# Adding the expert result to the residual in the transfer to the output instead of on VectorE

## Chip, cores and metric

The kernel runs on 1 core of one Trainium2 chip. The time is device microseconds of one execution; the figure used is the median of several runs.

## The reference

One layer of a diffusion backbone, for 128 context tokens and 512 latent tokens (640 in all, D = 1024), everything in float32. Cut to what this change touches, it is:

```python
x = x + g1 * mix                                   # after attention and DeltaNet
h = rms_norm(x, norm2_w) * (1.0 + sc2) + sh2
x = x + g2 * hier_moe(h, ...)                      # the layer's output y

def hier_moe(h, ...):                              # top-1 of 4 groups, then top-2 of 8 experts
    hid = silu(h @ w_exp_gate[e]) * (h @ w_exp_up[e])      # for each of 32 experts, D_FF 256
    return sum over the two chosen e of combine[e] * (hid @ w_exp_down[e])
```

## The kernel before

The 640 tokens are T = 5 tiles of P = 128 partitions x 1024 columns. Each engine has one program, written out by hand in order (`@block.sync`, `gpsimd`, `scalar`, `vector`, `tensor`); they meet through semaphores. DMAs are issued from SP, ACT and GpSimd (POOL), each with a queue of its own. After attention and DeltaNet, VectorE (DVE) adds the gated mix to the residual tile `x2` (L1475, L1476), the second norm writes `h2_tok` and GpSimd stores it into `h_scratch` in DRAM (L683). Then comes the routing: DVE picks group and experts, makes the flag `dense` (L1526, semaphore `dense_ready`), and works out lists of rows.

With the flag off, which is the case here, the experts run over TILES = 24 tiles of 128 rows (CAP = 96 rows for each expert). For each tile GpSimd gathers rows of `h_scratch` (L701), PE turns them (L2225), multiplies with the expert's gate and up weights (L2237), DVE multiplies the two halves (L1598), PE turns the product (L2245) and multiplies with the down weights (L2258). ACT and DVE copy the result out of PSUM (L1052, L1591) and GpSimd scatters it into `y_scratch` in DRAM (L708), the first choice of a token into its upper half and the second into its lower half. SP loads the gate and up weights (L533) and ACT the down weights (L1068) of 28 experts while this runs, each when its slot is free.

After the last scatter, SP loads both halves of `y_scratch` back, tile by tile, into the views `y_part(i, 0)` and `y_part(i, 1)` of the ring (L568). For each tile ACT multiplies the first by its weight (L1073, semaphore `weighted`). DVE adds the second times its weight (L1608), multiplies with the gate g2 (L1609), and adds the product to `x2` (L1610, semaphore `y_ready`); SP stores `x2` into the output `y` (L571, semaphore `y_out`) and waits for the five stores at the end. The lines on DVE are:

```python
for i in range(T):
    a, b = y_part(i, 0), y_part(i, 1)
    dve.wait_ge(S["weighted"], i + 1)
    step(v.scalar_tensor_tensor(a, b, wts[:, 2, i, :], a, ALU.mult, ALU.add))
    step(v.tensor_tensor(a, a, gate2_bc[:, c, :], ALU.mult))
    step(v.tensor_tensor(x2[:, i, :], x2[:, i, :], a, ALU.add), "y_ready")
```

`step` lets the engine wait for its own instruction before the next.

Of the kernel before, what the change touches and what calls it, by code (L numbers as in the profile page):

```python
# [10 lines left out]
ALU = mybir.AluOpType  # L11
# [9 lines left out]
T = TOK // P  # L21
# [80 lines left out]
def build(nc, t):  # L102
    with ExitStack() as ctx:
# [212 lines left out]
        for n in ("consts_in", "kv_ctx_in", "b_in", "c_in", "bias_in0", "bias_in1", "vband_in0", "vband_in1",  # L316
                  "silu_c", "mod_mm", "part_ready", "cols_mm", "modcol_ready", "diag_ready", "bc_mm", "bc_done", "ssq_ready", "h_ready", "hT_mod",
                  "hT_mm", "hT_ready", "proj_mm", "squared", "headsum", "headstd", "qk_ready", "qkT_mm",
                  "qkT_ready", "va_ready", "kctxT_mm", "k_out",
                  "score_mm", "max_ready", "exp_done", "prob_ready", "probT_mm", "probT_ready", "pv_mm", "pv_used",  # L320
                  "gate_mm", "part0_ready", "part1_ready", "g_raw", "g_act", "g_ready", "gc_used", "first_io", "first_spread",
                  "cm_mm", "xc_ready", "conv_ready", "ys_ready", "tok_mm", "tok_ready", "sq_ready", "sqsum", "sqstd",
                  "rope_done", "kqT_mm", "kqT_ready", "gram_kept", "solve_io", "solve_back", "state_in", "solved", "spread", "new_kept", "cstates_out", "phase", "pads",
                  "z_mm", "zs_ready", "ob_ready", "obT_mm", "obT_ready",
                  "sig_mm", "merge_mm", "sig_ready", "merged_ready", "mT_mm", "y_out", "mT_ready", "out_mm", "x2_ready",
                  "x_in", "x2_in", "logit_mm", "router_exp_in", "router_exp",
                  "eup_mm", "silu_done", "hid_ready", "hidT_mm", "hidT_ready", "down_mm", "acc_done", "y_ready",
                  
                  "dve_step", "act_step", "pool_step"):
            sem(n)  # L330
# [130 lines left out]
        def _(sp):  # L461
# [73 lines left out]
            def down_in(e):  # L535
                n = e % SLOTS_W
                sp.dma_start(edown[n], t["w_down"][e].rearrange("p (k n) -> p k n", k=2)).then_inc(S[f"w_down_in{n}"], 16)
# [14 lines left out]
            with sp.If(is_dense > 0):  # L552
                for e in range(SLOTS_W, N_EXPERTS):
                    sp.wait_ge(S["down_mm"], T * (e - SLOTS_W + 1))
                    up_in(e)
                    down_in(e)
            with sp.Else():
                for n in range(TILES):
                    for e in range(SLOTS_W, N_EXPERTS):
                        if last_tile(e - SLOTS_W) == n:  # L560
                            sp.wait_ge(S["eup_mm"], n + 1)
                            up_in(e)

                for n in range(3):
                    sp.wait_ge(S[f"expert_out{n}"], 16 * len(range(n, TILES, 3)))
                for i in range(T):
                    for r in range(2):
                        sp.dma_start(y_part(i, r), t["y_scratch"][(r * T + i) * P:(r * T + i + 1) * P, :]).then_inc(y_loaded(i)[0], 16)  # L568
            for i in range(T):
                sp.wait_ge(S["y_ready"], i + 1)  # L570
                sp.dma_start(t["y"][i], x2[:, i, :]).then_inc(S["y_out"], 16)  # L571
            sp.wait_ge(S["y_out"], 16 * T)


# [1 line left out]
        def _(pool):  # L576
# [7 lines left out]
                pool.dma_start(bias[:, u], t["bias"][u].rearrange("p (h k) -> p h k", h=H_A)).then_inc(S[f"bias_in{u}"], 16)  # L584

            pool.wait_ge(S["qk_ready"], T + 1)
            pool.dma_start(t["new_k"], qk_tok[:, T % 2, :]).then_inc(S["k_out"], 16)
            pool.wait_ge(S["va_ready"], 1)
            pool.dma_start(t["new_v"], va0).then_inc(S["k_out"], 16)
            for i in range(1, T):  # L590
                pool.wait_ge(S["va_ready"], i + 1)
                pool.dma_start(t["v_scratch"][i - 1], va_out[:, i % 2, :]).then_inc(S[f"v_scratch{i % 2}"], 16)
# [3 lines left out]
            for m in range(N_CB):  # L596
                if m == 2:
                    pool.wait_ge(S["pv_mm"], 8)
                    pool.wait_ge(S["k_out"], 32)
                    pool.dma_start(rope, t["rope"].rearrange("p (a b c) -> p a b c", a=4, b=2)).then_inc(S["b_in"], 16)  # L600
                if m >= 2:
                    pool.wait_ge(S["pv_mm"], 8 * m)
                for j in range(2):
                    for r in range(4):
                        pool.dma_start(vband[r * BAND_W:(r + 1) * BAND_W, m % 2, j, :],
                                       grid[4 * j + r, BAND_START[m]:BAND_START[m] + BAND_W, :]).then_inc(S[f"vband_in{m % 2}"], 16)
                if m == 3:
                    pool.dma_start(bias[:, 0], t["bias"][2].rearrange("p (h k) -> p h k", h=H_A)).then_inc(S["bias_in0"], 16)
# [84 lines left out]
            with pool.If(is_dense <= 0):  # L693

                pool.wait_ge(S["slots_ready"], 1)
                pool.wait_ge(S["rows_clear"], 1)
                for e in range(TILES + 3):
                    if e < TILES:
                        if e >= 4:
                            pool.wait_ge(S["rowsT_mm"], 2 * (e - 3))  # L700
                        pool.indirect_dma_start(out=rows_in[e % 4], out_offset=None, in_=t["h_scratch"],  # L701
                                                in_offset=bass.IndirectOffsetOnAxis(ap=slots[:, 0, e:e + 1], axis=0),
                                                bounds_check=TOK - 1, oob_is_err=False).then_inc(S[f"rows_in{e % 4}"], 16)
                    if e >= 3:
                        o = e - 3
                        pool.wait_ge(S["acc_done"], o + 1)
                        pool.wait_ge(S["s_out2"], o + 1)
                        pool.indirect_dma_start(out=t["y_scratch"], out_offset=bass.IndirectOffsetOnAxis(ap=slots[:, 1, o:o + 1], axis=0),  # L708
                                                in_=rows_out[o % 3], in_offset=None,
                                                bounds_check=2 * TOK - 1, oob_is_err=False).then_inc(S[f"expert_out{o % 3}"], 16)  # L710


        @block.scalar
# [363 lines left out]
        def _(dve):  # L1077
# [50 lines left out]
            for u in range(2 * T):  # L1128
                hs = headstat[:, u % 2, :]
                dve.wait_ge(S["squared"], u + 1)  # L1130
                step(v.tensor_reduce(hs[:, 0:8], square[:, u % 2, :].rearrange("p (h c) -> p h c", h=H_A), AX_X, ALU.add), "headsum")
                dve.wait_ge(S["headstd"], u + 1)
                step(v.reciprocal(hs[:, 16:24], hs[:, 8:16]))
                if u >= 2:
                    dve.wait_ge(S["qkT_mm"], u - 1)
                if u == T + 2:
                    dve.wait_ge(S["k_out"], 16)
                q = qk_tok[:, u % 2, :].rearrange("p (h c) -> p h c", h=H_A)
                step(v.tensor_tensor(q, banks[u % 4][:, :].rearrange("p (h c) -> p h c", h=H_A),
                                     hs[:, 16:24].unsqueeze(2).to_broadcast([P, H_A, D_HA]), ALU.mult))  # L1140
                w = rows[:, R_QN:R_QN + 64] if u < T else rows[:, R_KN:R_KN + 64]
                step(v.tensor_tensor(q, q, w.unsqueeze(1).to_broadcast([P, H_A, D_HA]), ALU.mult), "qk_ready")
# [30 lines left out]
            def tok_out(c, b, main=7):  # L1173

                dve.wait_ge(S["tok_mm"], c + 1)
                if c == 0:
                    dve.wait_ge(S["k_out"], 32)
                    for n in range(2):
                        dve.wait_ge(S[f"v_scratch{n}"], 32)
                    dve.wait_ge(S["qkT_mm"], 2 * T)  # L1180
                    dve.wait_ge(S["kctxT_mm"], 1)
                step(v.tensor_copy(qkv[:, 0, c * P:(c + 1) * P], banks[b][:, KEYS:HALF]))
                step(v.tensor_copy(qkv[:, 1:T, c * P:(c + 1) * P], banks[main][:, :].rearrange("p (a b) -> p a b", a=4)), "tok_ready")
# [395 lines left out]
            with dve.Else():  # L1579
# [24 lines left out]
                for i in range(T):  # L1604
                    c = min(i, 1)
                    a, b = y_part(i, 0), y_part(i, 1)
                    dve.wait_ge(S["weighted"], i + 1)
                    step(v.scalar_tensor_tensor(a, b, wts[:, 2, i, :], a, ALU.mult, ALU.add))  # L1608
                    step(v.tensor_tensor(a, a, gate2_bc[:, c, :], ALU.mult))  # L1609
                    step(v.tensor_tensor(x2[:, i, :], x2[:, i, :], a, ALU.add), "y_ready")  # L1610


        @block.tensor
# [749 lines left out]
```

## Time and profile before

| what | us |
|---|---|
| median of 3 runs | 1249.64 |
| lowest and highest | 1248.31, 1255.67 |
| the profiled execution, its own time | 1249.9 |
| its span, first to last instruction | 1248.1 |
| what lies around the span | 1.8 |
| PE busy | 1116.6 |
| DVE busy | 448.6 |
| GpSimd busy | 168.5 |

Times of the trace count from the start of the span. The profile shows one execution, and its own time stands 0.3 us above the median. A share of DMA is the mean over the core's 16 DMA engines. "To landing" is from the issue of a DMA to the signal that its data are there.

### The profile page before, as it was taken

The page shows a single profiled execution, that of the slowest core. Times are in us where ns is not written, and L with a number is a line of the kernel's source. Part 1 is how long each engine was busy: PE and PEld are TensorE (multiplying, and loading weights), DVE is VectorE, ACT ScalarE, POOL GpSimd, SP SyncE. Part 2 cuts the span into 40 slices and gives each one's busy share as a digit, 9 for nine tenths or more (in the row PEclk, how much of TensorE's full clock was granted, in tenths as well). Part 3 has the DMA queues.
Part 4 walks back from the last instruction along what each step waited for, and adds up shares of the span by engine and source line. Part 5 has one row for each costly group of instructions (what it writes and reads, how often), then busy time and mean ns, then how long its engine had stood idle before and what let it go on. Part 6 is the DMA issues. An engine that isn't in the chain of part 4 may idle for free.

```text
span 1248.1 us, 15933 instructions
## 1 busy us (share of the span) xinstructions
PE 1116.6 (89%) x6262; PEld 595.0 (48%) x6262; DVE 448.6 (36%) x868; ACT 332.6 (27%) x656; POOL 168.5 (13%) x260
## 2 busy tenths in 40 slices
PE   2699999999998989989999999999469999999990
PEld 1244456666555689986444444444233333333320
DVE  1222126777775755645411101223511111111115
ACT  4112134556553343325220000111211111111111
POOL 0000020011000346751000000000111111111100
PEclk9799999999999899999999999999769999999995
DMA  8802233335110113102021111132438999999926
GB/s 334 370 1 76 93 118 144 143 145 203 68 68 27 40 24 108 25 5 93 23 116 67 68 68 67 68 152 101 169 102 303 374 377 390 391 379 382 374 96 257
DMA packets 44192, 199.99 MB, mean 160 GB/s; under 512 B 18320, under 2 KB 23904, under 8 KB 32080
## 3 DMA queue, kind: packets, MB, share of 16 engines
q1 hardware_dynamic: 28544, 142.56, 29.9%
q10 hardware_dynamic: 4608, 30.18, 6.5%
q0 software_dynamic: 10960, 26.17, 5.8%
q8 instruction: 52, 0.85, 0.3%
q14 instruction: 28, 0.23, 0.1%
HBM read 190.69 MB, written 22.87 MB: 171 GB/s over the span
## 4 chain that ended last, share of the span: by engine, by line
PE 74%; DVE 10%; DMA 8%; ACT 3%; issue 3%; POOL 2%; SPq 0%; DVEq 0%; POOLq 0%; ACTq 0%
PE bank L1672 24%; PE bank L2237 10%; PE bank L1777 7%; PE bank L2258 6%; DMA arena<-h_scratch,arena 4%; PE bank L2094 3%; PE bank L2092 3%; PE bank L2225 2%; PE bank L1936 2%; PE bank L1826 2%; PE bank L1630 1%; PE bank L1946 1%; DMA arena<-in_w_blocks 1%; PE bank L1645 1%; PE bank L1762 1%
## 5 line engine op out<-in xcount | busy, mean ns | idle before, releaser
L1672 PE MATMUL bank<-arena 128*128 128x512 f32 x704 | 309.3, 595 | 4.4 <-DVE arena L1125 3.5
L1672 PEld LDWEIGHTS bank<-arena 128*128 128x128 f32 x704 | 132.3, 190 | 165.7 <-issue 164.6
L2237 PE MATMUL bank<-arena 128*32 128x512 f32 x1536 | 172.1, 599 | 1.3 <-DVE arena L1585 1.3
L1777 PE MATMUL bank<-arena 128*128 128x320 f32 x384 | 119.7, 453 | 0.0
L2237 PEld LDWEIGHTS bank<-arena 128*32 128x32 f32 x1536 | 48.1, 110 | 107.8 <-issue 107.8
L2258 PE MATMUL bank<-arena 128*32 128x512 f32 x768 | 87.4, 595 | 0.8 <-ACT arena L1065 0.8
L1777 PEld LDWEIGHTS bank<-arena 128*128 128x128 f32 x384 | 69.5, 192 | 35.4 <-issue 10.8
L1598 DVE TENSOR_TENSOR arena<-arena,bank 128x256 f32<-128x256 f32 x24 | 10.1, 421 | 175.2 <-ACT arena L1059 175.2
L708 POOL DMA_INDIRECT y_scratch<-arena x24 | 24.4, 1016 | 248.1 <-DVE arena L1591 248.1
L1463 DVE TENSOR_TENSOR arena<-arena,bank 128x512 f32<-128x512 f32 x10 | 6.9, 687 | 135.8 <-PE bank L2094 135.8
L988 ACT ACTIVATE arena<-bank 128x512 f32<-128x512 f32 x20 | 11.9, 597 | 145.3 <-PE bank L1672 145.2
L1059 ACT ACTIVATE arena<-bank 128x256 f32<-128x256 f32 x24 | 9.2, 385 | 146.4 <-PE bank L2237 146.4
L2258 PEld LDWEIGHTS bank<-arena 128*32 128x32 f32 x768 | 22.4, 109 | 48.7 <-issue 47.7
L1170 DVE SCALAR_TENSOR_TENSOR arena<-arena 128x642 f32<-128x642 f32 x48 | 42.6, 888 | 1.7
L629 POOL TENSOR_TENSOR arena<-arena 128x512 f32<-128x512 f32 x30 | 36.9, 1231 | 40.3 <-PE bank L1936 31.9
L1591 DVE COPY arena<-bank 128x512 f32<-128x512 f32 x24 | 16.6, 692 | 71.2 <-PE bank L2258 71.2
L683 POOL DMA_DIRECT2D h_scratch<-arena x5 | 2.7, 534 | 284.3 <-DVE arena L1113 284.3
L1826 PE MATMUL bank<-arena 128*128 128x512 f32 x80 | 39.0, 637 | 1.3 <-ACT arena L846 1.3
L809 ACT ACTIVATE arena<-bank 128x384 f32<-128x384 f32 (+1 forms) x40 | 17.9, 449 | 69.5 <-PE bank L1762 59.8
L1052 ACT ACTIVATE arena<-bank 128x512 f32<-128x512 f32 x24 | 14.3, 598 | 82.7 <-PE bank L2258 82.7
L2092 PE MATMUL bank<-arena 128*128 128x512 f32 x80 | 36.0, 592 | 0.0
L2094 PE MATMUL bank<-arena 128*128 128x512 f32 x80 | 36.0, 591 | 0.0
(297 smaller groups left out, 1478.1 us busy)
## 6 DMA issues: line engine op xcount, KB each, us to landing
arena<-in_w_up SPq DMA_DIRECT2D x32, 2048.0 KB, 15.5
arena<-in_w_blocks SPq DMA_DIRECT2D x27, 2048.0 KB
arena<-in_w_down ACTq DMA_DIRECT2D x28, 1024.0 KB, 8.6
arena<-y_scratch SPq DMA_DIRECT2D x10, 512.0 KB, 9.4
arena<-in_bias POOLq DMA_DIRECT2D x3, 1536.0 KB, 11.4
arena<-in_w_down SPq DMA_DIRECT2D x4, 1024.0 KB, 8.2
arena<-in_x SPq DMA_DIRECT2D x5, 512.0 KB, 9.0
gram_scratch<-arena SPq DMA_DIRECT2D x10, 256.0 KB, 2.5
```

The costliest lines, as they stand in the source:

```text
L629: step(pool.tensor_tensor(mask_of(p, n, d), U["gramT"][p % 2], level_mask[:, d, n - 1, :].unsqueeze(1).to_broadcast([P, H_B, P]), ALU.mult ...
L708: pool.indirect_dma_start(out=t["y_scratch"], out_offset=bass.IndirectOffsetOnAxis(ap=slots[:, 1, o:o + 1], axis=0), in_=rows_out[o % 3], ...
L1170: step(v.scalar_tensor_tensor(y, xc[:, c % 2, j:j + YC], conv_w[:, c, j:j + 1], y, ALU.mult, ALU.add), "conv_ready" if j == CONV_K - 1 els ...
L1672: last = mm(bank, hT[:, k, tok0[i]:tok0[i] + P], w[:, k, :], start=(k == 0), stop=(k == KC - 1))
L1777: last = mm(banks[5 + half][:, 0:HTOK], w[:, k, :], hT[:, k, half * HTOK:(half + 1) * HTOK], start=(k == 0), stop=(k == KC - 1))
L1826: last = mm(banks[4 + i % 2][:, :], hT[:, k, tok0[i]:tok0[i] + P], w[:, k, :], start=(k == 0), stop=(k == KC - 1))
L1936: last = mm(banks[2 * d][:, h * P:(h + 1) * P], mask_of(p, n, d)[:, h], U["inv"][:, h], start=True, stop=True)
L2092: mm(banks[b][:, :], oaT[:, k, tok0[i]:tok0[i] + P], w[:, k, :], start=(k == 0), stop=(k == 3))
L2094: last = mm(banks[b + 1][:, :], obT[:, k, tok0[i]:tok0[i] + P], w[:, 4 + k, :], start=(k == 0), stop=(k == 3))
L2225: last = nc.tensor.transpose(banks[g][:, a * P:(a + 1) * P], rows_in[e % 4][:, k * P:(k + 1) * P], ident)
L2237: last = mm(banks[2 + e % 2][at, :], rowsT[e % 2][:, k, at], eup[expert % SLOTS_W][:, k, :], start=(k == 0), stop=(k == KC - 1))
L2258: last = mm(banks[6 + n][at, :], hidT[:, e % 2, k * P + at.start:k * P + at.stop], edown[expert % SLOTS_W][:, k, n * HALF:(n + 1) * HALF], ...
```

## The change

The residual's part of the output is stored first. On SP, with the flag off, five stores of `x2` into `y` are issued as soon as the flag is read, ahead of the loop that loads the experts' weights. With the flag on they stay at the end. DVE no longer adds to `x2`: L1610 is gone and `y_ready` comes from L1609. GpSimd, after its last scatter, waits for the five stores (`y_out`), then, for each tile, for `y_ready`, and issues a transfer of `y_part(i, 0)` into `y` with `accum_op=ALU.add`, which adds what it brings to what lies in DRAM. At the end GpSimd waits for these five. For that its semaphore `k_out`, used for two earlier stores, is renamed `pool_out` in all places.

```diff
@@ SP
                     sp.wait_ge(S["down_mm"], T * (e - SLOTS_W + 1))
                     up_in(e)
                     down_in(e)
+                for i in range(T):
+                    sp.wait_ge(S["y_ready"], i + 1)
+                    sp.dma_start(t["y"][i], x2[:, i, :]).then_inc(S["y_out"], 16)
             with sp.Else():
+                for i in range(T):
+                    sp.dma_start(t["y"][i], x2[:, i, :]).then_inc(S["y_out"], 16)
                 for n in range(TILES):
                     for e in range(SLOTS_W, N_EXPERTS):
                         if last_tile(e - SLOTS_W) == n:
...
                 for i in range(T):
                     for r in range(2):
                         sp.dma_start(y_part(i, r), t["y_scratch"][(r * T + i) * P:(r * T + i + 1) * P, :]).then_inc(y_loaded(i)[0], 16)
-            for i in range(T):
-                sp.wait_ge(S["y_ready"], i + 1)
-                sp.dma_start(t["y"][i], x2[:, i, :]).then_inc(S["y_out"], 16)
             sp.wait_ge(S["y_out"], 16 * T)
@@ GpSimd
-            pool.dma_start(t["new_k"], qk_tok[:, T % 2, :]).then_inc(S["k_out"], 16)
+            pool.dma_start(t["new_k"], qk_tok[:, T % 2, :]).then_inc(S["pool_out"], 16)
             pool.wait_ge(S["va_ready"], 1)
-            pool.dma_start(t["new_v"], va0).then_inc(S["k_out"], 16)
+            pool.dma_start(t["new_v"], va0).then_inc(S["pool_out"], 16)
...
                                                 bounds_check=2 * TOK - 1, oob_is_err=False).then_inc(S[f"expert_out{o % 3}"], 16)
+                pool.wait_ge(S["y_out"], 16 * T)
+                for i in range(T):
+                    pool.wait_ge(S["y_ready"], i + 1)
+                    pool.dma_start(t["y"][i], y_part(i, 0), accum_op=ALU.add).then_inc(S["pool_out"], 16)
+                pool.wait_ge(S["pool_out"], 32 + 16 * T)
@@ DVE
                     step(v.scalar_tensor_tensor(a, b, wts[:, 2, i, :], a, ALU.mult, ALU.add))
-                    step(v.tensor_tensor(a, a, gate2_bc[:, c, :], ALU.mult))
-                    step(v.tensor_tensor(x2[:, i, :], x2[:, i, :], a, ALU.add), "y_ready")
+                    step(v.tensor_tensor(a, a, gate2_bc[:, c, :], ALU.mult), "y_ready")
```

## Rows read from the trace of the kernel before

**Rows 1.** Page, part 1: busy us (share of span), instructions.

```profile
PE 1116.6 (89%) x6262; PEld 595.0 (48%) x6262; DVE 448.6 (36%) x868; ACT 332.6 (27%) x656; POOL 168.5 (13%) x260
```

**Rows 2.** The chain that ended last, its end: start us, us, what.

```profile
1216.93 2.61 DMA y_scratch<-arena
...
1225.88 1.30 DVE arena L1608
...
1227.20 1.24 DVE arena L1609
...
1243.83 1.23 DVE arena L1610
```

**Rows 3.** Groups by line, stretch 1218 to 1249: busy us, mean ns, idle before.

```profile
L1608 DVE SCALAR_TENSOR_TENSOR arena<-arena 128x1024 f32<-128x1024 f32 x5 | 6.4, 1285 | 9.9 <-ACT arena L1073 9.8
L1609 DVE TENSOR_TENSOR arena<-arena 128x1024 f32<-128x1024 f32 x5 | 6.1, 1226 | 0.2
L1610 DVE TENSOR_TENSOR arena<-arena 128x1024 f32<-128x1024 f32 x5 | 6.1, 1226 | 0.2
```

**Rows 4.** Timeline of the tail: the last two ACT operations.

```profile
1232.32 1.15 ACT L1073 ACTIVATE arena<-arena 128x1024 f32<-128x1024 f32 x1 [1.44 <-DMA arena<-y_scratch]
...
1235.19 1.15 ACT L1073 ACTIVATE arena<-arena 128x1024 f32<-128x1024 f32 x1 [1.72 <-DMA arena<-y_scratch]
```

**Rows 5.** Tail, stretches: length, busy by engine, TensorE clock, DMA share, GB/s.

```profile
1224.00:1226.00 2.00, 0.00 (x0) 0.00 (x0) 0.12 (x1) 1.15 (x1) 0.00 (x0) 0.50 1.04 424
1234.00:1236.00 2.00, 0.00 (x0) 0.00 (x0) 1.97 (x2) 0.81 (x1) 0.00 (x0) 0.50 1.02 414
1240.00:1242.00 2.00, 0.00 (x0) 0.00 (x0) 1.97 (x2) 0.00 (x0) 0.00 (x0) 0.50 0.02 4
```

**Rows 6.** Line L551 on SP: durations in ns, first and last start.

```profile
L551 SPq TENSOR_LOAD <-arena x1: 478/478/478, 902.0 to 902.0; - x1
```

**Rows 7.** Two stretches of 1 us after the h_scratch store of 848.39.

```profile
849.00:850.00 1.00, 1.00 (x3) 0.38 (x2) 0.00 (x0) 0.00 (x0) 0.00 (x0) 1.00 0.53 221
850.00:851.00 1.00, 1.00 (x4) 0.42 (x3) 0.00 (x0) 0.00 (x0) 0.00 (x0) 1.00 0.73 303
```

**Rows 8.** One stretch of 19 us of the routing.

```profile
895.00:914.00 19.00, 7.54 (x32) 7.19 (x32) 9.02 (x29) 1.25 (x2) 0.03 (x1) 0.50 0.00 0
```

**Rows 9.** The chain that ended last, where the experts start.

```profile
913.97 4.19 DMA arena<-h_scratch,arena
...
921.05 9.06 PE bank L2237 x64
```

**Rows 10.** Timeline around the h_scratch stores on GpSimd's queue.

```profile
848.39 0.53 POOL L683 DMA_DIRECT2D h_scratch<-arena  x1 [13.22 <-DVE arena L1113]
...
878.92 1.23 DVE L1113 TENSOR_TENSOR arena<-arena 128x1024 f32<-128x1024 f32 x1
...
880.44 0.53 POOL L683 DMA_DIRECT2D h_scratch<-arena  x1 [2.25 <-DVE arena L1113]
```

**Rows 11.** DMA issues, 846 to 856 us: times, KB each, median us to landing.

```profile
h_scratch<-arena POOLq DMA_DIRECT2D x1, 512.0 KB, 2.9
```

**Rows 12.** Tile out_y, the five L571 on SP's queue: issue to landing.

```profile
L571 SPq DMA_DIRECT2D out_y<-arena x5: 332/333/338, 1229.7 to 1245.1; - x5
...
DMA to landing us min/median/max: 2.6/2.6/6.6
```

**Rows 13.** One stretch of 8 us, the x tiles loading on GpSimd's queue.

```profile
584.00:592.00 8.00, 8.00 (x20) 3.43 (x19) 5.79 (x10) 6.10 (x9) 1.86 (x4) 1.00 0.96 346
```

**Rows 14.** Line L678, the five x tiles on GpSimd's queue: issue to landing.

```profile
DMA to landing us min/median/max: 4.0/6.4/7.9
```

**Rows 15.** DMA queues, 876 to 892 us: packets, MB, engines share; landing us.

```profile
q1 hardware_dynamic: 255, 3.65, 58.9%
q0 software_dynamic: 288, 1.05, 16.0%
...
h_scratch<-arena POOLq DMA_DIRECT2D x2, 512.0 KB, 10.0
```

More of the change, by code:

```diff
@@ L318, in build @@
                   "hT_mm", "hT_ready", "proj_mm", "squared", "headsum", "headstd", "qk_ready", "qkT_mm",
-                  "qkT_ready", "va_ready", "kctxT_mm", "k_out",
+                  "qkT_ready", "va_ready", "kctxT_mm", "pool_out",
                   "score_mm", "max_ready", "exp_done", "prob_ready", "probT_mm", "probT_ready", "pv_mm", "pv_used",
@@ L598, in _ @@
                     pool.wait_ge(S["pv_mm"], 8)
-                    pool.wait_ge(S["k_out"], 32)
+                    pool.wait_ge(S["pool_out"], 32)
                     pool.dma_start(rope, t["rope"].rearrange("p (a b c) -> p a b c", a=4, b=2)).then_inc(S["b_in"], 16)
@@ L1136, in _ @@
                 if u == T + 2:
-                    dve.wait_ge(S["k_out"], 16)
+                    dve.wait_ge(S["pool_out"], 16)
                 q = qk_tok[:, u % 2, :].rearrange("p (h c) -> p h c", h=H_A)
@@ L1176, in tok_out @@
                 if c == 0:
-                    dve.wait_ge(S["k_out"], 32)
+                    dve.wait_ge(S["pool_out"], 32)
                     for n in range(2):
```

## The prediction

> **What bounds the kernel now.** I read the views from the whole to the edit. The head of the page [rows 1] gives the scale: PE is busy for 89% of the span and DVE for 36%, so an operation of DVE counts only where PE isn't running. The chain that ended last, read at its end [rows 2], shows such a place. The last scatter of expert rows lands at 1219.54 us (1216.93 + 2.61), the first reload of y_scratch follows, then one ACT multiply, and from 1225.88 to 1245.06 DVE alone: five tiles of three operations, L1608, L1609 and L1610, back to back. The groups of that stretch [rows 3] give 1285, 1226 and 1226 ns for one. So the tail from 1219.5 to 1248.1 has three possible bounds: the reloads, DVE, and the last store. The timeline [rows 4] shows when the reloads let go: the fifth L1073 on ACT starts at 1235.19, 2.87 us after the fourth (the others are some 2.6 us apart). The stretches of 2 us [rows 5] show why not faster: the 16 DMA engines are full (shares of 1.04 and 1.02, 424 and 414 GB/s) while the reloads run, and idle between the stores later. DVE is the bound after 1236 only because it needs some 3.84 us for each tile where the reloads need 2.6.
>
> **Part 1, what leaves DVE.** Five L1610 leave, each 1.24 us and a gap of 0.02 in the chain: 5 x 1.26 = 6.3 us. L1609 and L1608 stay: 1.30 + 0.02 + 1.24 = 2.56 us of work for each tile. With that pace DVE would start tile 4 at 1225.88 + 4 x 2.58 = 1236.2; ACT has tile 4 ready at 1235.19 + 1.15 = 1236.34. So the reloads and ACT are late next, by a hair, and DVE would end at 1236.34 + 0.1 + 2.56 = 1239.0 where it now ends at 1245.06: 6.06 us earlier, if the reloads keep their times.
>
> **Part 2, the residual's five stores leave the end for the time of dense_ready.** SP reads the dense flag at 902.0 and needs 0.48 us for it [rows 6]; it would then issue five stores of 512 KB. One such store occupies the 16 engines for 1.26 us: the one on GpSimd's queue at 848.39 shows shares of 0.53 and 0.73 in two stretches of 1 us [rows 7], and nothing around them; so five need 6.3 us and are through by about 911. In that time the engines are idle (share 0.00 from 895 to 914) [rows 8], and the first gather of rows, which is on the chain with 4.19 us, is issued at 913.97 [rows 9]. SP's next weights wait for the first product of L2237, which ends at 930.1 (921.05 + 9.06). Cost: nothing; idle DMA engines hide it. If that cover were gone (the stores 3 us late or more), the gathers would meet them, and at most the whole 6.3 us would fall on the chain. Nothing is queued behind the stores on SP in that stretch, and the x2 tile that they read has been complete since the last L1476, which precedes the routing.
>
> **Part 3, the accumulating transfers.** GpSimd waits for y_out (long reached), then for y_ready tile by tile, and issues five transfers; nothing else is queued on it behind the last scatter, so its waits hold up nobody. Two small costs are seen: DVE to GpSimd takes 0.29 us (L1113 ends at 880.15, L683 starts at 880.44) [rows 10] where SP now issues at once, and a plain 512 KB store takes 2.9 us from issue to landing on GpSimd's queue [rows 11] against 2.6 us on SP's [rows 12]. Together some 0.6 us back.
>
> The trace of before has no transfer that adds. Its work on the engines, W for each 512 KB, is bounded by rows: below, a plain store, 1.26 us (an extra read can't make it less). Above, a load and a store of 512 KB that don't overlap at all: the five x tiles on the same queue kept the engines busy for 0.96 of 8 us, 1.54 each [rows 13]; with 1.26 that is 2.8 us. And if in addition nothing of one accumulation overlaps with the next, it is the two landings, 4.0 [rows 14] + 2.9 = 6.9 us each; I keep that as the far end. I take twice the plain store, W = 2.52 us: the old values are 512 KB to be read beside the new ones, for 512 KB written, and it lies near the sum of the two nearest rows, 2.8.
>
> The Trainium skill speaks against this change here. In "Collectives: The Full Stack", Part 3 (why ReduceScatter is half of AllGather), it says that an add in a DMA engine costs no time of its own, but needs two source reads on one read ring, so throughput halves; its measured 32.35 GB/s on two engines would make, as an estimate, 259 GB/s on 16, 2.0 us for each tile, and 1247.6 us for the kernel by the sum below. No run here shows it yet.
>
> **The sum.** Up to 1235.2 the engines are full with reloads [rows 5], so whatever the accumulations move before that pushes the reloads back by as much; the total work is what counts. Five accumulations have 5 x 2.52 = 12.6 us of work: 1235.2 + 12.6 = 1247.8. The last byte to landing takes 0.55 us (the store issued at 848.39 stops moving at about 850.75 and lands at 851.3): 1248.35. From the last landing to the end of the span there is now 0.4 us (1245.1 + 2.6 = 1247.7, span 1248.1), and 1.8 us lie around the span (1249.9 and 1248.1). That gives 1250.5 for the profiled execution. It is 0.3 above the median of 1249.64, so on the median's scale 1250.2; I say 1250. The 6 us saved on DVE are spent on the DMA engines: the tail turns from DVE-bound into DMA-bound. The break-even is at W = (1247.7 - 0.55 - 1235.2) / 5 = 2.39 us.
>
> **Rivals.** (a) The add is free: W is near 1.26 us. Then four accumulations are through by 1240.3 (1235.2 + 5.1) and only the last counts: DVE ends at 1239.0, issue at 1239.3, landing 2.9 us later, 0.4 and 1.8 us: 1244.4, on the median's scale 1244.1. For it: reading and writing sides of an engine work at once in a plain copy. Against it: the second read has to go somewhere. Between W = 1.26 and 2.0 it gives 1244 to 1247.5.
>
> (b) The reloads lose half of the engines to the accumulations. Now a store waits behind the reloads on the same queue (the longest landing of out_y is 6.6 us against a median of 2.6) [rows 12]; on GpSimd's queue it would compete with them. If the two queues took equal turns from 1229.7, when the first accumulation starts to move, the 5.5 us of reloads left would last until 1240.7, ACT and DVE for tile 4 until 1244.6, the last accumulation would move from 1245.9 to 1248.4 and land at 1249.0: 1251.2 with 0.4 and 1.8, 1250.9 on the median's scale. Against equal turns: two stores on GpSimd's queue beside weight loads moved 1.05 MB while the loads moved 3.65 MB, and took 10.0 us to land instead of 2.9 [rows 15]. Equal turns between queues are what the Trainium skill states in "DMA: Bandwidth & Descriptors", Queues, rings and completion order; the trace's share of a quarter (1.05 of 4.70 MB) doesn't bear out the half.
>
> (c) The other side: accumulations that don't overlap. If each one has to read before it writes and the next one waits, the price is 6.9 us for each tile at the place where the store is now: 1228.7 + 5 x 6.9 = 1263.2, and 1265.4 with the end, 1265.1 on the median's scale, slower than before by 1.2%. It decides from W = 2.39 us on, and passes 1% only from about 6.3 us each. For it: no row bounds the add. Against it: transfers of this queue do overlap where they only copy (the five x tiles land 4.0 to 7.9 us after their issue and take 7.7 us of the engines in all) [rows 13, 14].
>
> (d) The early stores collide with the first gathers: 1 to 6 us, 1251 to 1256. Little in the idle stretch speaks for it. That the change doesn't act at all is excluded, as L1608 to L1610 stand in the branch that it edits [rows 2].
>
> **How the numbers follow.** Forecast (W from 2.0 to 2.8, 1247.5 to 1251.7): 0.45. (a): 0.22. (b): 0.08. W from 2.8 to 6.3 (1251.7 to 1262): 0.13, two thirds of it below 1257. (c) proper: 0.09. (d): 0.03. The predicted time is 1250. The range 1243.5 to 1257 takes in (a) with its end, (b), (d) and the slow cases up to W of some 4 us, about 0.86. One per cent is 12.5 us, about what a measurement of this kernel can tell from no change. No part of the tail that this change touches holds so large a gain (the most is 5.5 us): faster 0.02. Slower by over 1% needs (c): 0.10. Within 1%: 0.88.
>
> **What would show it.** DVE ends with pairs L1608 and L1609, near 1239 to 1240, if the reloads are hardly disturbed, or near 1244 under (b). The window from 903 to 911 shows 2.6 MB of stores, and the first gather still takes some 4.2 us. After 1236 the DMA share stays at 1.0 until about 1248 if W is near 2.5; if it falls to gaps of idle time, (a) holds; if it is low while accumulations are in flight, (c) does. The chain's end reads DMA out_y rather than DVE. The prediction is wrong if the time from the last accumulation's issue to its landing is near 3 us (too high a forecast) or beyond 10 us (too low).

## The result, and the profile after

The changed kernel takes 1254.08 us (median of 20 runs, 1251.24 to 1258.13) against 1249.68 (20 runs of before): ratio 1.0036, 95% interval 1.0024 to 1.0047. It is 4.4 us slower. The prediction of 1250, no change, has the size within 0.4% and misses a loss that is small but clear. The profiled execution took 1255.76 us with a span of 1254.0, and its experts ended 1.3 us later than those of before; so the tail is best compared from the first reload on, issued at 1219.62 before and 1220.89 after.

The chain that ended last, at the end of the changed kernel (answers to [rows 2]; start, us, what):

```profile
1218.21 2.60 DMA y_scratch<-arena
...
1225.34 13.36 DMA arena<-y_scratch
...
1238.79 1.16 ACT arena L1080
...
1240.04 1.30 DVE arena L1615
...
1241.36 1.24 DVE arena L1616
1242.59 0.28 issue
1242.88 0.84 POOL out_y L716
```

DVE is off the chain but for one pair; the reloads take its place, and then the accumulations. The chain as shown ends at 1243.7, 10.3 us before the span does. Two views fill that gap. First the stretches of 2 us (answer to [rows 5]; length, busy time of PE, PEld, DVE, ACT, POOL, then TensorE clock, DMA share, GB/s):

```profile
1230.00:1232.00 2.00, 0.00 (x0) 0.00 (x0) 1.76 (x2) 0.58 (x2) 0.98 (x1) 0.50 1.04 424
...
1234.00:1236.00 2.00, 0.00 (x0) 0.00 (x0) 1.93 (x3) 1.15 (x1) 0.38 (x1) 0.50 1.01 299
...
1238.00:1240.00 2.00, 0.00 (x0) 0.00 (x0) 0.00 (x0) 1.15 (x1) 0.85 (x1) 0.50 1.06 209
...
1246.00:1248.00 2.00, 0.00 (x0) 0.00 (x0) 0.00 (x0) 0.00 (x0) 0.00 (x0) 0.50 1.05 209
1248.00:1250.00 2.00, 0.00 (x0) 0.00 (x0) 0.00 (x0) 0.00 (x0) 0.00 (x0) 0.50 0.23 43
1250.00:1252.00 2.00, 0.00 (x0) 0.00 (x0) 0.00 (x0) 0.00 (x0) 0.00 (x0) 0.50 0.00 0
```

The engines stay full from the reloads until 1248.4, as the prediction's sum has it, and the rate halves where only accumulations are left: 424 GB/s to 209. Then the DMA engines and the computing engines are idle for over 5 us. The operations at line L103, the end of the program, say why (durations in ns, first and last start), the first fence from the changed kernel, the second from the kernel before:

```profile
L103 SPq DRAIN  x1: 7/7/7, 1226.2 to 1226.2; - x1
...
L103 POOLq DRAIN  x1: 4376/4376/4376, 1249.4 to 1249.4; - x1
```

```profile
L103 POOLq DRAIN  x1: 5177/5177/5177, 1216.7 to 1216.7; - x1
...
L103 SPq DRAIN  x1: 7/7/7, 1247.9 to 1247.9; - x1
```

Each engine drains before the program ends. SP's drain takes 7 ns, GpSimd's some 4 to 5 us. Before, SP ended last and GpSimd had drained 26 us earlier, beside the reloads. Now GpSimd waits for its five transfers and drains after that, from 1249.36 to 1253.74.

The early stores and the accumulations in the view of the tile out_y (answers to [rows 12]; issue durations in ns, then issue to landing):

```profile
L562 SPq DMA_DIRECT2D out_y<-arena x5: 349/780/1212, 902.2 to 905.1; - x5
L716 POOL DMA_DIRECT2D out_y<-arena x5: 839/849/980, 1230.5 to 1242.9; - x5
...
DMA to landing us min/median/max: 2.9/5.6/8.7
```

The early stores, in the stretches of the routing, and the first gather in the chain (answers to [rows 8] and [rows 9]):

```profile
902.00:904.00 2.00, 0.00 (x0) 0.00 (x0) 1.83 (x6) 0.00 (x0) 0.00 (x0) 0.50 0.49 195
904.00:906.00 2.00, 0.00 (x0) 0.00 (x0) 1.93 (x3) 0.00 (x0) 0.00 (x0) 0.50 1.00 401
...
908.00:910.00 2.00, 2.00 (x11) 2.00 (x11) 0.00 (x0) 0.00 (x0) 0.00 (x0) 0.50 0.79 313
910.00:912.00 2.00, 1.51 (x8) 1.35 (x7) 0.34 (x2) 0.00 (x0) 0.00 (x0) 0.50 0.00 0
```

```profile
913.18 4.24 DMA arena<-h_scratch,arena
```

They are through before 910, ahead of the gather's issue at 913.18, and the gather takes 4.24 us where it took 4.19.

### The profile page after: what moved, and what is told of

It is laid out like the page before. It is cut to its first block, busy times and chain, and to the rows that moved or that the text cites. A ratio compares the mean times of both kernels' runs of the same rounds, so it can differ in the third digit from the quotient of the medians.

```text
span 1254.0 us, 15935 instructions
## 1 busy us (share of the span) xinstructions
PE 1117.2 (89%) x6262; PEld 595.3 (47%) x6262; DVE 442.5 (35%) x863; ACT 332.3 (26%) x656; POOL 172.4 (14%) x265
## 3 DMA queue, kind: packets, MB, share of 16 engines
q1 hardware_dynamic: 28544, 142.56, 29.8%
## 4 chain that ended last, share of the span: by engine, by line
PE 72%; DMA 10%; DVE 9%; issue 3%; ACT 3%; POOL 2%; SPq 1%; DVEq 0%; POOLq 0%; ACTq 0%
PE bank L1678 24%; PE bank L2243 9%; PE bank L1783 7%; DMA arena<-h_scratch,arena 6%; PE bank L2264 6%; PE bank L2100 3%; PE bank L2098 3%; PE bank L1942 2%; PE bank L2231 2%; PE bank L1832 2%; PE bank L1636 1%; PE bank L1952 1%; DMA arena<-in_w_blocks 1%; PE bank L1651 1%; DMA arena<-y_scratch 1%
## 5 line engine op out<-in xcount | busy, mean ns | idle before, releaser
L1678 PE MATMUL bank<-arena 128*128 128x512 f32 x704 | 309.3, 595 | 4.4 <-DVE arena L1132 3.5
L631 POOL TENSOR_TENSOR arena<-arena 128x512 f32<-128x512 f32 x30 | 36.9, 1230 | 40.3 <-PE bank L1942 31.9
L1832 PE MATMUL bank<-arena 128*128 128x512 f32 x80 | 39.0, 637 | 1.3 <-ACT arena L853 1.3
L2231 PE MATMUL bank<-arena 128*128 128x128 f32 x192 | 27.1, 286 | 10.5 <-DMA arena<-h_scratch,arena 10.5
L816 ACT ACTIVATE arena<-bank 128x384 f32<-128x384 f32 (+1 forms) x40 | 17.9, 448 | 69.5 <-PE bank L1768 59.9
L2098 PE MATMUL bank<-arena 128*128 128x512 f32 x80 | 36.0, 592 | 0.0
```

The costliest lines, as they stand in the source:

```text
L631: step(pool.tensor_tensor(mask_of(p, n, d), U["gramT"][p % 2], level_mask[:, d, n - 1, :].unsqueeze(1).to_broadcast([P, H_B, P]), ALU.mult ...
L1678: last = mm(bank, hT[:, k, tok0[i]:tok0[i] + P], w[:, k, :], start=(k == 0), stop=(k == KC - 1))
L1832: last = mm(banks[4 + i % 2][:, :], hT[:, k, tok0[i]:tok0[i] + P], w[:, k, :], start=(k == 0), stop=(k == KC - 1))
L2098: mm(banks[b][:, :], oaT[:, k, tok0[i]:tok0[i] + P], w[:, k, :], start=(k == 0), stop=(k == 3))
L2231: last = nc.tensor.transpose(banks[g][:, a * P:(a + 1) * P], rows_in[e % 4][:, k * P:(k + 1) * P], ident)
```

## The experiments

All tails stand in one table, worked out from the timeline of each profiled execution and from its rows at L103: us from the issue of the first reload to the start of the fifth ACT operation (the last reload has come), to DVE's end, to the end of the span, and GpSimd's final drain. Each ratio is against runs of the kernel before that were taken beside it, with medians of 1249.68 for the changed kernel, 1250.12 for the next four rows, 1250.74 for the four from the memset on, and 1249.74 for the last two.

| kernel | median us, ratio (95%) | last reload | DVE ends | GpSimd drain | span ends |
|---|---|---|---|---|---|
| before | - | 15.6 | 25.4 | 5.2, hidden | 28.5 |
| changed | 1254.08, 1.0036 (1.0024 to 1.0047) | 17.9 | 21.7 | 4.38 | 33.1 |
| SP waits | 1251.31, 1.0020 (1.0010 to 1.0030) | 17.8 | 21.6 | 8.42 | 30.5 |
| before, GpSimd waits last | 1254.02, 1.0027 (1.0011 to 1.0043) | 16.4 | 25.5 | 3.97 | 32.5 |
| plain transfers | 1249.43, 0.9991 (0.9977 to 1.0004) | 18.0 | 21.8 | 4.38 | 29.8 |
| early stores only | 1250.41, 1.0007 (0.9995 to 1.0018) | 15.6 | 25.5 | 5.2, hidden | 28.5 |
| memset before the drain | 1255.92, 1.0038 (1.0023 to 1.0054) | 18.3 | 22.1 | 4.38 | 33.4 |
| held until reloaded | 1260.88, 1.0070 (1.0050 to 1.0091) | 15.2 | 19.1 | 4.38 | 38.7 |
| tiles 0, 1 | 1248.96, 0.9979 (0.9963 to 0.9994) | 17.9 | 23.0 | 12.0, hidden | 27.0 |
| tiles 0 to 2 | 1247.58, 0.9973 (0.9955 to 0.9991) | 19.6 | 24.6 | 11.4, hidden | 28.2 |
| tiles 2, 3 | 1247.97, 0.9987 (0.9975 to 0.9999) | 15.4 | 23.0 | 8.0, ends with SP's | 27.7 |
| tiles 1 to 3 | 1248.47, 0.9990 (0.9977 to 1.0002) | 15.7 | 21.6 | 8.5, ends last by 0.2 | 26.8 |

**The drain.** Theory: the loss is GpSimd's drain, which the change puts behind the last transfer; the accumulations themselves cost what the prediction's sum says. Two edits test it from both sides, one that takes the drain off the path of the changed kernel and one that puts it onto the path of the kernel before:

```diff
--- changed kernel, SP waits
                         sp.dma_start(y_part(i, r), ...).then_inc(y_loaded(i)[0], 16)
+                sp.wait_ge(S["pool_out"], 32 + 16 * T)
...
-                pool.wait_ge(S["pool_out"], 32 + 16 * T)
--- kernel before, GpSimd waits last
                                                 bounds_check=2 * TOK - 1, oob_is_err=False).then_inc(S[f"expert_out{o % 3}"], 16)
+                pool.wait_ge(S["y_out"], 16 * T)
```

> The changed kernel, but SP instead of GpSimd waits for the five accumulating transfers, so GpSimd comes to its end-of-program drain (4.38 us, from 1249.36 in the changed kernel's trace) as soon as it has issued the last one. Theory A, the drain is a piece of its own that only has to start earlier: it runs from about 1243.8 to 1248.2 beside the last transfers, and the time falls by 4.4 us to about 1249.7, level with the kernel before (ratio 1.000). Rival B, the drain begins its work only when GpSimd's transfers have landed: no gain, about 1254 (ratio 1.0035). Rival C, the loss is not the drain but somewhere ahead of the tail: about 1254 too, with a short drain at the end.

Measured: 1251.31, 2.8 us less than the changed kernel; the tail is 2.5 us shorter (33.1 to 30.5). That lies between A and B, and the rows at L103 show why:

```profile
L103 POOLq DRAIN  x1: 8421/8421/8421, 1241.4 to 1241.4; - x1
...
L103 SPq DRAIN  x1: 7/7/7, 1248.0 to 1248.0; - x1
```

SP drains as soon as the last accumulation has landed, at 1248.0. GpSimd's drain, begun with the issue of that accumulation, ends only at 1249.8 (1241.4 + 8.42): it begins early, but its last 2 us come after the landing. So about half of the drain's 4.4 us lies beside the transfers here and the other half behind them; that half is the 2.0 us by which the tail still exceeds that of before. C is out: the drain is long, and the time did fall.

> The kernel before with one wait more: GpSimd waits for the last five plain stores of SP before it ends. Nothing accumulates. Theory A, the drain costs some 4.4 to 5.2 us whenever GpSimd ends last: 1254.2, ratio 1.0036 without any accumulation. Rival B, the drain is long only behind a transfer that GpSimd itself issued a short time before (its last one is 30 us old here; the drain at 548 us, long after its transfers, took 0.29 us): about 1250, ratio 1.000 to 1.0005.

Measured: 1254.02 against 1250.12, ratio 1.0027 (1.0011 to 1.0043): nearly the whole loss without a single accumulation. Theory A holds and B is out: the drain is long though GpSimd's own last transfer landed 28 us earlier:

```profile
L103 SPq DRAIN  x1: 7/7/7, 1250.4 to 1250.4; - x1
L103 POOLq DRAIN  x1: 3967/3967/3967, 1250.4 to 1250.4; - x1
```

A third edit tried to pay the drain early, with `step(pool.memset(rows_in[0][:, 0:8], 0.0))` on GpSimd between its last issue and its last wait:

> The changed kernel with one small memset (8 columns) on GpSimd behind its last accumulating transfer, ahead of its last wait. In the runs so far GpSimd's drain takes 0.3 to 0.5 us beyond its work where compute instructions of GpSimd stand between its last transfer and the drain (the barrier at 548 us, the memsets at 881 to 885), and 4.0 to 4.4 us where none does. Theory A, a compute instruction behind the last issue pays that price while the transfers are in flight: the final drain falls below 1 us and the time by about 4 us, to 1250.1, ratio 1.000. Rival, the drain's length is set by the end of the program: it stays at 4.4 us and the time at 1254, ratio 1.0035.

Measured: 1255.92, ratio 1.0038, and the drain takes 4.38 us as before. My theory on what the drain waits for fell. The rival holds in that this drain keeps its length; what sets it isn't shown. What GpSimd does in those 4 us stays open.

**What an addition costs.** `accum_op=ALU.add` is taken out, so that the output lacks the residual:

> The changed kernel with plain instead of accumulating transfers on GpSimd's queue; the residual is left out of the output. If an accumulation occupies the engines for 2.5 us and a plain store for 1.26, the reloads are less delayed, the last store is issued about 1.7 us earlier and lands 2.9 us later instead of 6.3: the time falls by some 5 us to about 1249, ratio 0.9995. Rival, the price lies in GpSimd's queue and not in the addition: 1254, ratio 1.0035.

Measured: 1249.43, which is 4.65 us less than the changed kernel; the tails of the two profiled executions show 3.3 us of it (33.1 and 29.8), the rest isn't seen in them. The last reload and DVE's end stay where they were (18.0 and 21.8 against 17.9 and 21.7 in the table), against the 1.7 us that I expected there; the gain in the tail is all in how soon GpSimd's queue is worked off, the last transfer landing 2.9 us after its issue where the last accumulation needed 6.3 (1242.88 to 1249.2, just ahead of the drain). So the reloads are delayed by the presence of GpSimd's transfers, adding or not, and the addition doubles the time that a transfer needs on the engines, as a second read would; the reads themselves don't show in the trace. A stretch of the changed kernel in which hardly anything but accumulations ran gives the price of one:

```profile
1238.00:1248.00 10.00, 0.00 (x0) 0.00 (x0) 2.51 (x2) 1.15 (x1) 1.69 (x2) 0.50 1.07 211
```

512 KB at 211 GB/s are 2.48 us; a plain store takes 1.26.

**The early stores.** Into the kernel before, only the five stores of `x2` behind the dense flag are put, and the last five write over them:

> The kernel before with the five early stores of the residual added (the last stores write over them). By the prediction they are hidden in the routing: 1249.7, ratio 1.000. Rival (d), they meet the first gathers: 1 to 6 us more, ratio 1.001 to 1.005.

Measured: 1250.41, ratio 1.0007 with an interval that includes 1, and a tail of 28.5 as before. The interval alone leaves room for 0.18%, some 2.2 us; the stretches of the changed kernel, where the stores are through before the first gather is issued, put rival (d) out.

**Is it the total work that counts?** GpSimd waits for `S["weighted"]` to reach T before its first accumulation:

> The changed kernel with GpSimd's first accumulation held back until the last reload has come and ACT has weighted it. Theory, the total work on the 16 engines counts: the reloads run undisturbed (fifth ACT operation 15.6 us after the first reload's issue instead of 17.9), DVE ends some 2 us earlier, but the five accumulations (12.6 us of engine work) begin 1 to 2 us later than what they would have gained, so the time is the same or up to 1.5 us longer: 1254 to 1255.5, ratio 1.0035 to 1.0045. Rival, the two queues slow each other beyond the sum of their work: up to 2 us faster than the changed kernel, 1252.

Measured: 1260.88, 6.8 us slower than the changed kernel; neither. The reloads do run undisturbed (15.2) and DVE ends 2.6 us earlier. But my own sum was made carelessly: first issue 16.9 us after the first reload, 1.06 to the first movement, 12.4 of work, 0.55 to landing make 30.9, 2.6 later than the changed kernel's last landing of 28.3. The other 3 us (the last landing is at 33.9) stand in the view of the tile out_y and in stretches of this kernel:

```profile
L717 POOL DMA_DIRECT2D out_y<-arena x5: 980/1542/2042, 1235.1 to 1237.6; - x5
```

```profile
1236.00:1237.00 1.00, 0.00 (x0) 0.00 (x0) 0.97 (x1) 0.00 (x0) 1.00 (x4) 0.50 0.98 66
1237.00:1238.00 1.00, 0.00 (x0) 0.00 (x0) 0.26 (x1) 0.00 (x0) 1.00 (x3) 0.50 0.54 78
...
1240.00:1242.00 2.00, 0.00 (x0) 0.00 (x0) 0.00 (x0) 0.00 (x0) 0.00 (x0) 0.50 0.98 147
1242.00:1244.00 2.00, 0.00 (x0) 0.00 (x0) 0.00 (x0) 0.00 (x0) 0.00 (x0) 0.50 1.07 211
```

Issued in one burst, the five issues overlap and last up to 2.04 us each instead of 0.85, and the transfers move 66 and 78 GB/s at first, and 147 later, instead of 211. The slow start isn't the burst's own, though. With tiles 2 and 3 accumulated (below), the first accumulation is issued alone at 1233.74 and meets idle engines as well (as in the view above, the first movement falls inside the first stretch that has any):

```profile
1234.00:1235.00 1.00, 0.00 (x0) 0.00 (x0) 0.96 (x2) 0.00 (x0) 0.70 (x1) 0.50 0.00 0
1235.00:1236.00 1.00, 0.00 (x0) 0.00 (x0) 0.96 (x2) 0.00 (x0) 0.00 (x0) 0.50 1.03 78
1236.00:1237.00 1.00, 0.00 (x0) 0.00 (x0) 1.00 (x1) 0.00 (x0) 0.90 (x1) 0.50 0.86 123
```

It lands 5.5 us after its issue there and 5.6 here, where my sum has 1.06 + 2.48 + 0.55 = 4.1: half of the 3 us. The other half comes with the burst, in which the second accumulation lands 4.0 us behind the first instead of 2.5. What slows either wasn't tried, so this run doesn't settle whether the total work alone counts.

**A mixture.** The prediction's view, that DVE has too much and the DMA engines then too much, suggests accumulating only some tiles; SP stores the others plainly and waits for everything, so that GpSimd's drain is hidden. For the set `A`:

```diff
@@ SP, early stores
-                for i in range(T):
+                for i in A:
                     sp.dma_start(t["y"][i], x2[:, i, :]).then_inc(S["y_out"], 16)
...
@@ SP, behind the reloads
+                for i in range(T):
+                    if i not in A:
+                        sp.wait_ge(S["y_ready"], i + 1)
+                        sp.dma_start(t["y"][i], x2[:, i, :]).then_inc(S["y_out"], 16)
+                sp.wait_ge(S["pool_out"], 32 + 16 * len(A))
...
@@ DVE
-                    step(v.tensor_tensor(a, a, gate2_bc[:, c, :], ALU.mult), "y_ready")
+                    step(v.tensor_tensor(a, a, gate2_bc[:, c, :], ALU.mult), "y_ready" if i in A else "dve_step")
+                    if i not in A:
+                        step(v.tensor_tensor(x2[:, i, :], x2[:, i, :], a, ALU.add), "y_ready")
```

GpSimd runs over `A` as well and has no last wait.

> As with three, but only the first two tiles are accumulated. DVE has three operations of 1.26 us more than in the changed kernel, two fewer than before: 2.5 us less than before if the reloads are hardly delayed, 1247.3, ratio 0.998. Rival as above: 1249.5, ratio 1.000.

> Only the first three tiles are accumulated by GpSimd (their residual stored early); DVE adds the residual of tiles 3 and 4 as before, SP stores those two and waits for everything. Theory: DVE has two operations of 1.26 us more than in the changed kernel and three fewer than before; three accumulations (7.5 us) fill the engines' idle time behind the reloads and end near 1243, GpSimd's drain near 1245; the last plain store lands near 1245: 1246 to 1247.5, ratio 0.997 to 0.998, faster than both. Rival, the delay of the reloads (2.3 us in the changed kernel) eats it: 1249, ratio 0.9995.

Measured: ratios 0.9979 (0.9963 to 0.9994) and 0.9973 (0.9955 to 0.9991), both faster than before; by the medians they are 5.1 and 6.5 us faster than the change, by the ratios 7 to 8. The reloads are delayed in both (17.9 and 19.6), as the rival has it, but that doesn't eat the gain. The trace with two tiles shows a tail 1.5 us shorter than before; the one with three shows only 0.3 us, but its execution is among the longer ones (1249.52 against a median of 1247.58).

> Tiles 2 and 3 are accumulated by GpSimd, tiles 0, 1 and 4 are added on DVE and stored by SP, which waits for all. Theory: an accumulation beside the reloads delays them (fifth ACT operation 17.9 us after the first reload's issue in the changed kernel and with tiles 0 and 1 accumulated, 15.6 before), one behind them does not; here the first accumulation is issued 16.5 us after the first reload, so the reloads keep 15.6, DVE ends after 13 operations at 22.9 and the span ends 26.0 us after the first reload's issue against 28.5 before and 27.0 with tiles 0 and 1: 1247.5, ratio 0.998. Rival, the place of the accumulations doesn't matter: 27.0, ratio 0.999.

> Tiles 1, 2 and 3 accumulated, 0 and 4 added on DVE. Theory: the first accumulation is issued 12.7 us after the first reload and delays the last reload by less than 1 us; DVE ends after 12 operations at 21.6 to 22, the three accumulations land by 24, GpSimd's drain ends 2.2 us behind them, the last store lands at 24.6: the span ends 25 to 26.2 us after the first reload's issue, 1246.5 to 1247.5, ratio 0.997 to 0.998. Rival, as with tiles 0 to 2 the reload of tile 4 comes 4 us late: 28 us, ratio 0.9995.

Measured: 0.9987 (0.9975 to 0.9999) and 0.9990 (0.9977 to 1.0002); the second interval includes 1. The step on the reloads holds, they keep 15.4 and 15.7; but the span ends at 27.7 and 26.8 instead of 26.0 and 25 to 26.2. The last plain store now meets the accumulations on the engines: it lands 4.3 and 4.6 us after its issue instead of 2.6. And GpSimd's drain, some 2.1 us behind the last accumulation, is no longer hidden: with tiles 2 and 3 it ends together with SP's, with tiles 1 to 3 it ends at 1244.57 (1236.03 + 8.545), 0.2 us behind SP's, and so ends the kernel:

```profile
L103 POOLq DRAIN  x1: 8545/8545/8545, 1236.0 to 1236.0; - x1
...
L103 SPq DRAIN  x1: 7/7/7, 1244.4 to 1244.4; - x1
```

Which of the four sets is best isn't told apart; their intervals overlap.

## Why the prediction was near, and where it failed

**The step that failed** is in the sum: "From the last landing to the end of the span there is now 0.4 us". Carried over to a kernel in which GpSimd ends last, that term is 4.8 us (1249.2 to 1254.0), 4.38 of it GpSimd's drain. The forecast of 1250.2 with 4.4 us more is 1254.6, against 1254.08 measured. The two edits to the waits show it from both sides: adding such a wait to the kernel before costs 3.9 us, taking it off GpSimd in the changed kernel gives 2.8 back. That 1254.08 still lies in the stated range is luck: the range reaches there for additions slower than 2.8 us each or for early stores that collide, and the additions took 2.48 and nothing collided. The prediction also took one per cent for about what a measurement can tell from no change; the interval here is 0.12% to either side. The row was there to be read: the drain of 5177 ns at 1216.7 stood in the trace of before, at L103, which no list of busy operations shows. Of a wait that moves to another engine I counted what is queued behind it in the program, and left out what the engine still does after the last line.

**Part 1** (five L1610 leave DVE) was right in what leaves: DVE ends 21.7 us after the first reload instead of 25.4. The sum had 6.06 us less, 19.4; the 2.3 us between are the later reloads, on whose times it had put the condition.

**Part 2** (early stores cost nothing) was right: through before 910, and no measurable time alone.

**Part 3** was right up to the last landing: W = 2.52 us was taken and 2.48 measured, and the engines, full throughout, set the last landing at 28.3 us behind the first reload; the sum had 28.7, and before it was 28.1. What DVE gives back went to the DMA engines, as the forecast says. The rule of the Trainium skill in "Collectives: The Full Stack", Part 3, that an add halves the throughput by its second read, agrees with the trace: 211 GB/s against the 401 and 406 of the plain early stores. The prediction's estimate of 259 GB/s, worked out from that section's figure, was too high.

**Rivals.** (a), a free add, is out by the halved rate. (b) was there in small: the last reload came 2.3 us later, not 5.5, and cost nothing of its own since the engines were full anyway. The two queues didn't take turns from the first accumulation on. The queues of the changed kernel from 1230 to 1234 and from 1234 to 1238 (answers to [rows 15]; packets, MB, share of the engines) show that GpSimd's queue, q0, moved nothing up to 1234, though its first accumulation was issued at 1230.51; only the end of the reloads on SP's queue, q1, shared the engines with it:

```profile
q1 hardware_dynamic: 452, 1.65, 104.5%
```

```profile
q0 software_dynamic: 104, 0.43, 55.5%
q1 hardware_dynamic: 190, 0.67, 47.9%
```

(c), 6.9 us for each accumulation, is out: they landed some 2.5 us apart with the engines full. (d) is out. None of the four had the end of the program in it.

## What to carry to other kernels

Before a last transfer is moved to another queue, read what each engine does between its last instruction and the end of the program: with a drain of 7 ns on SP and 4 us on GpSimd, the choice of the engine that waits last was worth 2.8 us in the changed kernel and 3.9 us in the kernel before. The add in the transfer freed DVE by doubling the transfer's work (2.48 us against 1.26). So it should pay where the DMA engines are idle next; here the first two or three of five tiles, with SP waiting last, beat both all five and none.

## What the runs showed that was not expected

GpSimd's drain at the end of the program takes 3.97 us even when its own last transfer landed 28 us earlier, and 4.38 us right behind its transfers. Begun early, it still ends 2.1 to 2.2 us after the last landing, in all five kernels here in which it begins beside accumulations. An accumulating transfer that meets idle engines starts slowly: 66 and 78 GB/s in its first two stretches of 1 us where five were issued in one burst, 78 and 123 where one was issued alone, against 211 under way. In the burst the issues also lasted up to 2.04 us each instead of 0.85. And transfers on GpSimd's queue moved nothing for over 3 us while reloads that were issued earlier on SP's queue filled the engines. The causes stay open.
